# Cross attention's output and the first mix: squares added on GpSimd, sums of squares placed around the last step, the mix in pairs of tiles

**Profiler page.** How to read it: one execution, slowest core, us unless ns; L and a number is a source line. 1 busy time by engine, 2 the same in 40 slices (tenths; PEclk the granted TensorE clock), 3 DMA queues, 4 the chain that set the end, 5 groups by cost and what they waited for, 6 DMA issues and landing times.

```text
span 3306.9 us, 65145 instructions
## 1 busy us (share of the span) xinstructions
PE 3188.1 (96%) x23206; PEld 2749.1 (83%) x23206; DVE 2284.4 (69%) x3387; ACT 1505.3 (46%) x2115; POOL 346.0 (10%) x526
## 2 busy tenths in 40 slices
PE   7999999989999999999999999999999999999998
PEld 6887777877887888888888888888778888888887
DVE  6657656578777897776666667766666766666675
ACT  5543444456645555443443444444444434444443
POOL 2001022000033442200000000200002000000002
PEclk9999999989999999999999999999999999999999
DMA  6654446446762111666666666677436666666664
GB/s 194 165 153 118 135 134 175 133 127 175 208 193 80 35 35 31 179 183 185 184 187 186 190 186 188 169 191 190 126 103 178 181 188 185 184 185 187 185 189 142
DMA packets 1001281, 524.25 MB, mean 159 GB/s; under 512 B 25750, under 2 KB 996396, under 8 KB 1000620
## 3 DMA queue, kind: packets, MB, share of 16 engines
q1 hardware_dynamic: 995756, 507.99, 54.4%
q0 software_dynamic: 4560, 13.05, 1.1%
q10 hardware_dynamic: 816, 1.11, 0.1%
HBM read 513.69 MB, written 8.39 MB: 158 GB/s over the span
## 4 chain that ended last, share of the span: by engine, by line
PE 83%; DVE 7%; issue 4%; ACT 4%; POOL 1%; DMA 0%; ACTq 0%; DVEq 0%; POOLq 0%; SPq 0%; PEldq 0%
PE proj L302 48%; PE proj L304 24%; DVE w_low L258 1%; ACT w_high L271 1%; DVE g L314 1%; PE side L2272 1%; DVE w_low L274 1%; PE side L2253 1%; PE side L828 1%; PE side L537 0%; PE side L2385 0%; PE side L536 0%; DVE g L2723 0%; DVE g L2719 0%; ACT w_high L252 0%
## 5 line engine op out<-in xcount | busy, mean ns | idle before, releaser
L302 PE MATMUL proj<-b_pair,w_high 128*128 128x512 f32 x3872 | 1384.7, 401 | 26.9 <-DVE g L314 11.4
L302 PE MATMUL proj<-a_pair,w_high 128*128 128x512 f32 x3664 | 1296.9, 399 | 39.2 <-DVE a_pair L1712 18.4
L274 DVE TENSOR_TENSOR w_low<-w_raw,w_high 128x1024 fp32r<-128x1024 f32 x688 | 838.0, 1225 | 408.5 <-ACT w_high L271 404.9
L304 PE MATMUL proj<-b_pair,w_low 128*128 128x256 f32 x3872 | 1089.8, 281 | 0.0
L304 PE MATMUL proj<-a_pair,w_low 128*128 128x256 f32 x3664 | 1026.9, 280 | 0.0
L271 ACT ACTIVATE w_high<-w_raw 128x1024 fp32r<-128x1024 f32 x696 | 732.3, 1057 | 532.7 <-PE proj L304 527.2
L302 PEld LDWEIGHTS proj<-b_pair,w_high 128*128 128x128 f32 x3872 | 734.2, 190 | 212.3 <-issue 16.9
L302 PEld LDWEIGHTS proj<-a_pair,w_high 128*128 128x128 f32 x3664 | 692.7, 189 | 209.8 <-issue 22.2
L304 PEld LDWEIGHTS proj<-b_pair,w_low 128*128 128x128 f32 x3872 | 738.2, 191 | 0.2
L304 PEld LDWEIGHTS proj<-a_pair,w_low 128*128 128x128 f32 x3664 | 695.5, 190 | 0.1
L258 DVE TENSOR_TENSOR w_low<-w_raw,w_high 128x1024 fp32r<-128x1024 f32 x276 | 347.9, 1268 | 242.9 <-ACT w_high L252 236.7
(11 more groups left out here) (572 smaller groups left out, 2688.1 us busy)
## 6 DMA issues: line engine op xcount, KB each, us to landing
w_raw<-in_mlp_w_up_dram SPq DMA_DIRECT2D x256, 512.0 KB, 4.2
w_raw<-in_mlp_w_down_dram SPq DMA_DIRECT2D x256, 512.0 KB, 3.9
w_raw<-in_w_in_dram SPq DMA_DIRECT2D x112, 512.0 KB, 3.9
w_raw<-in_rwkv_w_rkv_dram SPq DMA_DIRECT2D x96, 512.0 KB, 4.2
w_raw<-in_w_kvf_dram SPq DMA_DIRECT2D x64, 512.0 KB, 4.2
w_raw<-in_w_out_dram SPq DMA_DIRECT2D x32, 512.0 KB, 3.9
w_raw<-in_rwkv_w_o_dram SPq DMA_DIRECT2D x32, 512.0 KB, 4.1
w_raw<-in_fox_w_q_dram SPq DMA_DIRECT2D x32, 512.0 KB, 4.0
```

The lines of the kernel that those rows point to most:

```text
L274: eng.tensor_tensor(wl[slot][:], raw[slot][:], wh[slot][:].bitcast(F32), ALU.subtract)\
L302: pe.matmul(ps[bank][:, :].rearrange("p (a n) -> p a n", a=2), wh[slot][:, k, :], pair[:, :, kk, :], start=kk == 0, stop=False)
L304: mm = pe.matmul(ps[bank][:, 0:S], wl[slot][:, k, :], pair[:, 0, kk, :], start=False, stop=kk == KT - 1)
```

**Old kernel.**

- time, median of 3 runs: 3312.57 us (3301.65 to 3313.51)
- the profiled execution: 3308.54 us, span 3306.9 us
- PE busy: 3188.1 us (96%)
- PEld busy: 2749.1 us (83%)
- DVE busy: 2284.4 us (69%)
- ACT busy: 1505.3 us (46%)
- POOL busy: 346.0 us (10%)
- granted TensorE clock, mean: 0.976
- share of the chain that ended last: PE 83%, DVE 7%, issue 4%, ACT 4%, POOL 1%

**Reference program.**

```python
x = x + memory_cross_attention(rmsnorm(x, norm_xattn), ...)   # ends in o @ w_o: 512 -> 2048
x = rmsnorm(x, final_norm)                                    # end of the first block
...
h = rms_norm(x, mix_norm)                                     # start of the second block
prev = jnp.pad(h, ((0, 0), (1, 0), (0, 0)))[:, :S]
xs = h[:, :, None, :] + (prev - h)[:, :, None, :] * x_mix     # six mixes, "r" is the first
rkv = jnp.einsum('bsnd,nde->bsne', xs[:, :, :3], w_rkv)       # three of 2048 x 2048
```

**Patch.** The squares of a step lie in one buffer, plain and scaled, two tiles of each. For the first six steps GpSimd adds the two tiles of either kind; the results of steps 0 to 3 are also added up into one buffer, those of steps 4 and 5 stay in buffers of their own. TensorE sums these three buffers with the ones: two of them after step 6, the third between the halves of step 7. The sums of steps 6 and 7 are made from the squares themselves, after step 7. A square buffer is now freed by GpSimd and not by TensorE. In the mix, rows, parts, adds, high and low parts go by pairs of tiles instead of groups of four, and the projection `rw_r` waits for each pair.

```diff
--- before.py
+++ after.py
@@ -297,8 +297,9 @@
                     pe.wait_ge(sem("w_lo"), n * 2 + j + 1)
                     for k in range(HALF):
                         kk = HALF * j + k
-                        if groups and kk % 4 == 0:
-                            pe.wait_ge(sem(groups[0]), groups[1](kk // 4))
+                        per = groups[2] if groups and len(groups) > 2 else 4
+                        if groups and kk % per == 0:
+                            pe.wait_ge(sem(groups[0]), groups[1](kk // per))
                         pe.matmul(ps[bank][:, :].rearrange("p (a n) -> p a n", a=2), wh[slot][:, k, :], pair[:, :, kk, :],
                                   start=kk == 0, stop=False)
                         mm = pe.matmul(ps[bank][:, 0:S], wl[slot][:, k, :], pair[:, 0, kk, :], start=False, stop=kk == KT - 1)
@@ -1557,16 +1558,26 @@
 
 
         H = G
-        SQX = [G[:, 4 * x:4 * x + 2, :] for x in range(2)]
-        SQG = [G[:, 4 * x + 2:4 * x + 4, :] for x in range(2)]
+        SQ = [G[:, 4 * x:4 * x + 4, :].rearrange("p (g x) n -> p g x n", g=2) for x in range(2)]
+        PAIR = [G[:, 8 + 2 * x:10 + 2 * x, :] for x in range(3)]
+        PAIRED = [1, 2, 4, 6, 8, 9]
 
         def xo_tensor(pe):
-            def sums(hc):
-                pe.wait_ge(sem("mean_sq"), 3 * hc + 3)
-                for x in range(2):
-                    pe.matmul(q[4][:, 0:S], ones[:], SQX[hc % 2][:, x, :], start=hc + x == 0, stop=hc + x == 8)
-                    mm = pe.matmul(q[5][:, 0:S], ones[:], SQG[hc % 2][:, x, :], start=hc + x == 0, stop=hc + x == 8)
-                mm.then_inc(sem("mean_used"), 1)
+            def sums(of, g, first=False, last=False):
+                return pe.matmul(q[4 + g][:, 0:S], ones[:], of, start=first, stop=last)
+
+            def pair_sums(u, count, first=False):
+                pe.wait_ge(sem("mean_used"), count)
+                for g in range(2):
+                    mm = sums(PAIR[u][:, g, :], g, first)
+                return mm
+
+            def step_sums(hc):
+                for g in range(2):
+                    pe.wait_ge(sem("mean_sq"), 3 * hc + 1 + 2 * g)
+                    for x in range(2):
+                        mm = sums(SQ[hc % 2][:, g, x, :], g, last=hc == 7 and x == 1)
+                return mm
 
             pe.wait_ge(sem("att_out"), 6)
             for hc in range(8):
@@ -1576,6 +1587,8 @@
                 if hc > 3:
                     pe.wait_ge(sem("xo_out"), hc - 3)
                 for o in range(2):
+                    if hc == 7 and o:
+                        pair_sums(2, PAIRED[5])
                     dst = q[hc % 4][:, S * o:S * o + S]
                     for k in range(4):
                         h_, l_ = (w[slot][:, :, :].rearrange("p k n -> p (k n)")[:, S * k + P * o:S * k + P * o + P] for w in (wh, wl))
@@ -1583,11 +1596,11 @@
                         pe.matmul(dst, h_, AL[:, k, :], start=False, stop=False)
                         mm = pe.matmul(dst, l_, AH[:, k, :], start=False, stop=k == 3)
                 mm.then_inc(sem("w_used"), 1)
-                if hc:
-                    sums(hc - 1)
-            sums(7)
-            pe.wait_ge(sem("mean_used"), 8)
-            pe.nop().then_inc(*once("row_sums"))
+                if hc == 6:
+                    pair_sums(0, PAIRED[3] + 1, True)
+                    pair_sums(1, PAIRED[4])
+            step_sums(6)
+            step_sums(7).then_inc(*once("row_sums"))
 
         def xo_scalar(act):
             act.activation(tokstat[:, 4:5], tokstat[:, 0:1], ACT.Sqrt)
@@ -1595,11 +1608,23 @@
                 split_high(act, 2 * N0["xo"] + hc + 4)
                 act.wait_ge(sem("xo_out"), hc + 1)
                 if hc > 1:
-                    act.wait_ge(sem("mean_used"), hc - 1)
-                act.activation(SQX[hc % 2], X[:, 2 * hc:2 * hc + 2, :], ACT.Square).then_inc(sem("mean_sq"), 1)
+                    act.wait_ge(sem("mean_used"), PAIRED[hc - 2])
+                act.activation(SQ[hc % 2][:, 0], X[:, 2 * hc:2 * hc + 2, :], ACT.Square).then_inc(sem("mean_sq"), 1)
                 for x in range(2):
-                    act.activation(SQG[hc % 2][:, x, :], X[:, 2 * hc + x, :], ACT.Square, scale=col("final_norm", 2 * hc + x))\
+                    act.activation(SQ[hc % 2][:, 1, x, :], X[:, 2 * hc + x, :], ACT.Square, scale=col("final_norm", 2 * hc + x))\
                        .then_inc(sem("mean_sq"), 1)
+
+        def xo_pool(pool):
+            pool.wait_ge(sem("att_out"), 6)
+            for hc in range(6):
+                pool.wait_ge(sem("mean_sq"), 3 * hc + 3)
+                if 1 < hc < 5:
+                    pool.wait_ge(sem("mean_used"), 2 * hc - 1)
+                pool.tensor_tensor(PAIR[0 if hc == 0 else 2 if hc == 5 else 1], SQ[hc % 2][:, :, 0, :], SQ[hc % 2][:, :, 1, :], ALU.add)\
+                    .then_inc(sem("mean_used"), 1)
+                if 0 < hc < 4:
+                    pool.wait_ge(sem("mean_used"), 2 * hc)
+                    pool.tensor_tensor(PAIR[0], PAIR[0], PAIR[1], ALU.add).then_inc(sem("mean_used"), 1)
 
         def xo_vector(dve):
             for hc in range(8):
@@ -1614,18 +1639,12 @@
             act.wait_ge(*after("row_rec"))
             act.activation(rstd[:, 0, :], q[4][:, 0:S], ACT.Sqrt, scale=1.0 / D, bias=eps[:, 0:1]).then_inc(*once("row_std1"))
 
-            def parts(g):
-                act.wait_ge(sem("x_rows"), g + 1)
-                xs_group_parts(act, "r", g)
-
-            parts(0)
-            parts(1)
-            xs_group_high(act, "r", 0)
-            parts(2)
-            xs_group_high(act, "r", 1)
-            parts(3)
-            xs_group_high(act, "r", 2)
-            xs_group_high(act, "r", 3)
+            for g in range(4):
+                for u in (2 * g, 2 * g + 1):
+                    act.wait_ge(sem("x_rows"), u + 1)
+                    xs_pair_parts(act, "r", u)
+                xs_pair_high(act, "r", 2 * g)
+                xs_pair_high(act, "r", 2 * g + 1)
 
         def mix_vector(dve, ch):
             dve.wait_ge(*after("row_sums"))
@@ -1636,26 +1655,22 @@
             dve.reciprocal(rstd[:, 1, :], rstd[:, 0, :]).then_inc(*once("row_rec"))
             dve.wait_ge(*after("row_rec"))
 
-            def rows(g):
-                dve.tensor_tensor(H[:, 4 * g:4 * g + 4, :], X[:, 4 * g:4 * g + 4, :],
-                                  rstd[:, 1, :].unsqueeze(1).broadcast_to([P, 4, S]), ALU.mult).then_inc(sem("x_rows"), 1)
-
-            def adds(g):
-                dve.wait_ge(sem("x_rows"), g + 1)
-                xs_group_adds(dve, "r", g)
-
-            rows(0)
-            rows(1)
-            adds(0)
-            rows(2)
-            xs_group_low(dve, "r", 0)
-            adds(1)
-            rows(3)
-            xs_group_low(dve, "r", 1)
-            adds(2)
-            xs_group_low(dve, "r", 2)
-            adds(3)
-            xs_group_low(dve, "r", 3)
+            def rows(u):
+                dve.tensor_tensor(H[:, 2 * u:2 * u + 2, :], X[:, 2 * u:2 * u + 2, :],
+                                  rstd[:, 1, :].unsqueeze(1).broadcast_to([P, 2, S]), ALU.mult).then_inc(sem("x_rows"), 1)
+
+            for u in range(3):
+                rows(u)
+            for g in range(4):
+                for u in (2 * g, 2 * g + 1):
+                    dve.wait_ge(sem("x_rows"), u + 1)
+                    xs_pair_adds(dve, "r", u)
+                if g < 3:
+                    rows(2 * g + 3)
+                xs_pair_low(dve, "r", 2 * g)
+                if g < 2:
+                    rows(2 * g + 4)
+                xs_pair_low(dve, "r", 2 * g + 1)
             dve.wait_ge(*after("row_std1"))
             ch.after(dve.reciprocal(rstd[:, 0, :], rstd[:, 0, :]))
 
@@ -1712,7 +1727,28 @@
             dve.tensor_tensor(dst[1][:, 4 * g:4 * g + 4, :], xt[:, 4 * g:4 * g + 4, :], dst[0][:, 4 * g:4 * g + 4, :].bitcast(F32),
                               ALU.subtract).then_inc(sem("xs_done"), 4)
 
+        def xs_pair_parts(act, mix, u):
+            for k in range(2):
+                xs_scalar_part(act, mix, 2 * u + k)
+
+        def xs_pair_adds(dve, mix, u):
+            for k in range(2):
+                xs_vector_add(dve, mix, 2 * u + k)
+
+        def xs_pair_high(act, mix, u):
+            c, dst, xt = MIXES[mix]
+            act.wait_ge(sem("xs_val"), made(mix, 2 * u + 1))
+            act.activation(dst[0][:, 2 * u:2 * u + 2, :], xt[:, 2 * u:2 * u + 2, :], ACT.Copy).then_inc(sem("xs_hi"), 2)
+
+        def xs_pair_low(dve, mix, u):
+            c, dst, xt = MIXES[mix]
+            dve.wait_ge(sem("xs_hi"), made(mix, 2 * u + 1))
+            dve.tensor_tensor(dst[1][:, 2 * u:2 * u + 2, :], xt[:, 2 * u:2 * u + 2, :], dst[0][:, 2 * u:2 * u + 2, :].bitcast(F32),
+                              ALU.subtract).then_inc(sem("xs_done"), 2)
+
         def xs_ready(mix):
+            if mix == "r":
+                return ("xs_done", lambda u: made(mix, 2 * u + 1), 2)
```

(3 more changed lines are left out.)

**Effect.** The kernel needs nearly the same time, 0.4% less.

The changed kernel takes 3294.14 us, the median of seven runs (3287.45 to 3307.44); the kernel before, beside it, 3311.9 us (3301.65 to 3313.51). The ratio is 0.996, with a 95% interval of 0.9947 to 0.9973, so between 9 and 17.5 us were gained; 0.996 of 3311.9 us is 13 us less, while the two medians lie 17.8 us apart. The profiled execution has a span of 3298.9 us instead of 3306.9.

The account below looks back on a forecast made before the run. TensorE was taken to bound the kernel (96% busy), with VectorE pacing the mix; 7.7 + 1.0 + 2.7 + 0.7 = 12.1 us off 3312.6 gave 3300.5 us, range 3290 to 3309 us.

Parts of the forecast that it names:

- Six step sums away, three half-size ones in: Output steps on TensorE: six of eight step sums go (10.3 us), three half-size ones come (2.6 us), saving 7.7 us.
- the two square buffers and the late reader: Output steps: two GpSimd additions, 3.7 us against a 2.88 us pace, absorbed by square buffers and the last combination's late reader.
- What an addition on GpSimd costs: GpSimd in the output steps: an addition of 512 columns takes up to twice 0.93 us.
- The other side: Output steps: GpSimd additions well over 2 us stall ScalarE, then TensorE; kernel near 3318 us; no separate chance given.
- Around the last step: Step 7's end to the statistics: step 6's sum fills the wait for squares, about 3.5 instead of 4.55 us, 1.0 less.
- The mix: 2.7 and 0.7 us expected: Mix: VectorE's chain in pairs 16.3 instead of 19.0 us, 2.7 less; two row blocks left instead of four, another 0.7.
- the base: Whole kernel before the change: 3312.6 us, the time from which the forecast subtracted its gain.

**Why the prediction was right, and its small misses.**

**The main cause.** TensorE set the pace of the eight steps, and the change took work off it; VectorE set the pace of the mix, and half-size pieces took its waits for ScalarE out (0.54, 1.25 and 1.25 us in the trace of before, none after). With the sums alone changed, the stretch from the first multiplication of the output projection to the row block that needs the last group of the mix fell from 61.70 us to 53.87, with the steps at 2.88 us instead of 4.60; with the mix in pairs alone it fell by 3.5 us; with both, to 50.67 us. The two parts act one behind the other, on different engines, and add up. The prediction named both and put 12.1 us on them, 1.0 us around the last step included; the stretch measured 11.0 us, and the whole kernel went from 3311.9 to 3294.1 us, ratio 0.996 with an interval of 9 to 17.5 us.

**Six step sums away, three half-size ones in: 7.7 us expected.** It measured 6.7 us. This is the step that was mis-sized. The prediction held that the two square buffers and the late reader would absorb GpSimd. They absorbed it for ScalarE, which waited 0.35 us once, but not for TensorE: the second of the three new sums, which reads the addition of step 4's squares, waited 0.54 us for GpSimd. With the additions cut to 8 columns the steps took 27.45 us instead of 28.24, so GpSimd's width costs 0.8 us. The rest of the miss, 0.2 us, is step 0, which begins under TensorE's low clock in every profile (granted 0.63 of full from 641 to 646 us in this one) and took 4.69 us instead of 4.46; with the sums alone changed it took 4.44 us, and the steps 27.99 us.

**What an addition on GpSimd costs.** Up to 1.85 us was expected for 512 columns, from twice the 0.93 us of 256. It is 1.30 us alone, and the longest took 2.04 to 2.36 us, when VectorE's low part of the weights, an operation of 1.23 us with two inputs, falls beside it. That one in turn rose to 2.24 us: one that began at 652.74 us, while GpSimd was busy until 653.90, ended 1.08 us after it. The Trainium skill, "SBUF — State Buffer", section "Who interferes with whom", says that a VectorE instruction with two SBUF inputs contends with a GpSimd instruction that reads SBUF, that the port pair they share is an exclusive lock, and that the order of issue decides which of them blocks. The trace agrees, with 2.24 us for 1.23, and with 0.68 us unchanged for the addition to the stream that has one input in PSUM: by the same section an instruction with at most one SBUF input does not contend, outside the modes that use two ports.

**The other side was real, and how near it was could be measured.** The prediction's strongest way to a slower kernel was GpSimd additions well above 2 us beside VectorE and ScalarE, with buffers that come free late. The additions did reach 2.36 us and VectorE's low part 2.24 us; ScalarE's plain squares stayed at 0.61 to 0.64 us. With six more additions of the same size the steps took 36.71 us instead of 28.24, ScalarE waited 3.30, 2.61 and 2.58 us for a square buffer, TensorE 4.92 and 1.69 us for GpSimd, its clock fell behind the first wait, and the kernel came out level with the one before (ratio 1.0001, 0.9981 to 1.002). In the change as it is, the fifth addition of squares comes just too late for TensorE, which is why this way cost 0.8 us and not the gain.

**Around the last step: 1.0 us expected, 0.9 measured.** From the end of step 7 to the first operation on the sums it is 3.66 us instead of 4.55, the same 3.66 us in every run that had the new order. The sum of step 6 fills the time in which ScalarE squares step 7.

**The mix: 2.7 and 0.7 us expected, 3.44 us measured together.** VectorE's chain from the first rows to the last low part is 16.35 us instead of 19.0, almost without a gap, as it was added up from half-size operations of 0.60 us. TensorE starts the last group before its second pair is ready; with the wait put back to four tiles, the first row block of that group started 16.40 us after the first rows instead of 15.62. So VectorE's part is 2.7 us and the finer wait's 0.8 us. The 15.62 us were the same, within 0.01 us, in runs with TensorE's clock up and in runs with it low. TensorE's clock was granted 0.50 of full, the 1.2 GHz level, from 680 to 690 us, behind 8 us without work; at that level the next two row blocks took up to 1.45 us instead of 0.80, which is a cost of the clock and not of the wait.

**The size of the total.** The predicted 3300.5 us stands 6.4 us above the measured median, though the stretch gained 1.1 us less than was summed up. Of that 0.7 us is the base (3312.6 against 3311.9 us). The other 6.8 us are most likely chance, for no mark of the two traces shows them: the medians lie 17.8 us apart, the ratio of 0.996 makes it 13 us and the marks 11.0, and 25 later runs of the kernel before had a median of 3307.9 us instead of 3311.9. Two things that move whole executions by this much are told below.

**What to carry to other kernels.**

Where TensorE sets the pace of a loop, a reduction over features with a matrix of ones is worth taking off it even if a slower engine needs longer for the additions, as long as its last result is asked for late; size the chain of the slower engine with the durations that it has beside VectorE, not alone, and look at which of its results is read first. In a chain on one engine that feeds TensorE, smaller pieces pay when the pieces of the partner engine then fit between, until the engine has no idle time left. A gain of 0.4% in a kernel whose executions spread over 0.4 to 0.7% is read from marks in the trace, since those stretches repeat to within some tenths of a microsecond.

**What the runs showed of the hardware that was not expected.**

TensorE has two paces under a granted clock of 1.00. A row block of `rw_r` (one matmul of 512 columns, one of 256) starts 0.353 us after the last in the profiles of before, after, the pairs alone and the narrow additions, and 0.347 us after it in the three others, 1.9% less, for the same instructions. GpSimd's stores, one a tile of 16 blocks, show it; this is GpSimd's timeline of the changed kernel:

```profile
714.37 0.54 POOL L1787 DMA_DIRECT2D rwkv_spill<-g  x1 [5.11 <-DVE g L315]
720.02 0.54 POOL L1787 DMA_DIRECT2D rwkv_spill<-g  x1 [5.12 <-DVE g L315]
```

And this is GpSimd's timeline of the kernel with the sums alone:

```profile
716.81 0.54 POOL L1795 DMA_DIRECT2D rwkv_spill<-g  x1 [5.00 <-DVE g L315]
722.36 0.54 POOL L1795 DMA_DIRECT2D rwkv_spill<-g  x1 [5.01 <-DVE g L315]
```

That is 5.65 against 5.55 us a tile. The pace is a matter of the execution and the stretch, not of the kernel: in the same profile of before a block takes 0.353 us at 2800 us and 0.347 us at 3100 us, and in that of after 0.347 us at both. Counted over the whole profiles, of some 350 groups of 16 row blocks that no wait interrupts 162 run at the slower pace in the one of before, 194 in the one of the changed kernel, and from 101 (six more additions) to 238 (narrow additions) in the others. At 0.11 us each that is 11 to 25 us an execution. What decides between the two paces was not tried.

It is not all of the spread of 3292 to 3315 us in 25 runs of the kernel before. A stage that none of the edits touches, from 983.5 to 1343.3 us in the profile of before, took 359.8 us there at a mean granted clock of 0.94, 357.9 us in the changed kernel at 0.96, and 352.2 us with six more additions at 0.98. The profile with six more additions was 19.0 us shorter than that of before; the pace makes 6.5 us of it, this stage 7.6 us and the stretch itself 2.6 us. That the clock is what shortened the stage is read from these figures and was not tried.

TensorE's clock came back at very different times after the gap before the mix: 3.9 us after the first row block with the pairs alone (687.29 to 691.2 us), 15.9 us after it with the sums alone (681.14 to 697.0 us), with gaps and row blocks of similar kind between. With the sums alone this cost 1.6 us: from row block 12 on six blocks took 3.86 us (693.22 to 697.08) instead of the 2.23 us of the kernel before (699.71 to 701.94).
